# Two transformer blocks on one core: the feed-forwards' high-weight products in one pass of 512 moving columns, with the low half copied by ScalarE and summed by VectorE

## The chip, the core and the metric

The kernel runs on one core of a Trainium2 chip, in one launch. The metric is the device time of that core in microseconds (us), the median of the runs. TensorE does the products; PSUM is its output memory, in banks of 512 float32 columns.

## What is computed

The input is a sequence of 256 tokens of width 1024, all in float32. Two blocks follow each other. The first has a mixer (differential attention and a gated linear recurrence), a feed-forward with a convolution, and a gated embedding; the second has a feed-forward, a mixer with two attentions, and a feed-forward, with scales and shifts from a conditioning vector `c` (the "modulation", a product of `silu(c)` with a matrix of 1024 x 9216). The three feed-forwards have a hidden width of 2816:

```
def conv_glu(h, w_gate, w_up, conv_w, conv_b, w_down):     # first
    a = h @ w_gate
    u = h @ w_up
    ...
    return (jax.nn.gelu(c, approximate=False) * u) @ w_down

def swiglu(h, w1, w3, w2):                                 # second and third
    return (jax.nn.silu(h @ w1) * (h @ w3)) @ w2
```

Here `c` is `a` convolved over three neighbouring tokens, per channel.

## The kernel before

**Split products.** Every weight and every activation is split in two: a high part, the value rounded to the format that TensorE multiplies, and a low part, the rest. A product is the sum of three: high weights times high activations, high weights times low activations, low weights times high activations. `whi` and `wlo` hold the weights' parts, `hh` and `hl` those of a feed-forward's input (8 tiles of 128 features by 256 tokens each), `oh` and `ol` those of its hidden vector.

**Chunks.** The weights come as 151 chunks of 1 MB (2048 columns on 128 partitions), in one order for all engines, through a ring of three buffers `raw`, `whi`, `wlo`. For chunk `b`, the DMA fills `raw`; ScalarE rounds it to `whi` (`hi`, L498) once the chunk three back is used; VectorE subtracts to get `wlo` (`lo`, L962); TensorE multiplies, and counts the semaphore `wt_used` up. `raw` is loaded again once `lo` has read it.

**A feed-forward** (`ffn`, on every engine; `f` is 0, 1 or 2) works in 11 pieces of 256 hidden channels. Piece 0's gate and up products stand ahead of the loop (`gemm_pair`). Then come ten steps `i` = 0 to 9, of three chunks each. On TensorE a step is: the gate product of piece `i+1` (`gemm`: 32 products with `whi`, alternately from `hh` and `hl`, L1761 and L1762, then 16 with `wlo`, L1766, each of 256 moving columns, all into one PSUM bank), the up product of piece `i+1` in the same way, and the down product of piece `i` (`down`), which needs that piece's hidden vector in its parts. In the last feed-forward `down` has tokens as rows and takes 24 products of 512 moving columns (L1778 to L1780). After the loop come piece 10's down product and the norm that follows. All matmuls into one bank accumulate.

**The other engines in a step.** ScalarE: `hi` of three chunks, the activation `gate` (L727), the rounding of the hidden vector `hidden_hi` (L732). VectorE, in this order: in the first feed-forward the convolution `conv` (six instructions, L1314 to L1316, from the gate's bank), `lo`, `hidden` (activation times the up bank, L1350), `lo`, a piece of the modulation's product (`ada_piece`, L1330 to L1342; in the second feed-forward it comes in two parts; in the third only for the first three pieces), `lo`, and `hidden_lo` (L1355), whose semaphore `flo_ready` lets the next `down` begin. The modulation's parts are summed over the partitions by small matmuls (`ada_fold`, L2098), which in the first two feed-forwards stand inside the last down product. Order on each engine is as written in the code; the engines meet by semaphores alone.

**The end.** In the last feed-forward the gain of the output is laid out as rows: VectorE writes `gdiag` (L1429), TensorE multiplies it by ones into `gate_rows` (L2135), ScalarE copies it (L717).

Of the kernel before, what the change touches and what calls it, by code (L numbers as in the profile page):

```python
# [133 lines left out]
def two_blocks(nc, A, out):  # L134
    with ExitStack() as ctx:
# [19 lines left out]
        hh = sb("hh", [KT, S], F32R)  # L155
        hl = sb("hl", [KT, S], F32R)
# [48 lines left out]
        accv = psA[:, :, :].rearrange("p a (b c) -> p (a b) c", b=2)  # L205

# [73 lines left out]
        ada_t, ada_parts = take(512), take(4 * 72)  # L280
        part_sum = adar[0].rearrange("p (a b) -> p a b", a=4)
# [205 lines left out]
        def _(act):  # L487
# [21 lines left out]
            def norm(m, need, shift, meanwhile=None, first=0):  # L509
# [17 lines left out]
                if m == 3:  # L527
                    act.wait_ge(sem("mean1_ready"), 1)
                    a_.activation(rootv[:, :], psS[:, 0:S], ACT.Ln, bias=eps).then_inc(sem("final_ln"), 1)
                    act.wait_ge(sem("final_ln"), 1)  # L530
                    a_.activation(rootv[:, :], rootv[:, :], ACT.Exp, scale=-0.5).then_inc(sem("final_ready"), 1)
# [181 lines left out]
            def gate_rows():  # L713

                for half in range(2):
                    act.wait_ge(sem("gate_rows"), half + 1)
                    a_.copy(grow[:, 512 * half:512 * half + 512], psX[:, 2 + half, :]).then_inc(sem("gate_rows_set"), 1)  # L717

            def ffn(b, f, before_last=None):

                def gate(i):

                    if f == 0:
                        act.wait_ge(sem("conv_ready"), i + 1)
                    else:
                        act.wait_ge(sem("wt_used"), b + 3 * i + (1 if isinstance(i, int) and i == 0 else 0))
                    a_.activation(f_g, f_t if f == 0 else psW[:, 0, :].rearrange("p (a s) -> p a s", a=2),  # L727
                                  ACT.Gelu if f == 0 else ACT.Silu).then_inc(sem("ge_ready"), 1)
# [26 lines left out]
                gate(0)  # L755
# [188 lines left out]
        def _(dve):  # L944
# [20 lines left out]
            def modulation(pieces, c0, c1):  # L965

                dve.wait_ge(sem("ada_fold"), pieces)
                link(v_.tensor_tensor(modT[:, c0:c1], psS[:, 256 + c0:256 + c1], colB("ada_b", c0, c1 - c0), ALU.add))
# [331 lines left out]
            upp = psW[:, 1, :].rearrange("p (a s) -> p a s", a=2)  # L1300

            def conv(f, nb_, i, first):

                dve.wait_ge(sem("wt_used"), nb_ + 1 + 3 * i)
                gatep = psW[:, 2 if first and isinstance(i, int) and i == 0 else 0, :].rearrange("p (a s) -> p a s", a=2)
                if first:
                    dve.wait_ge(sem("ge_ready"), FSTEP * f + i + first)
# [36 lines left out]
            def hidden(f, nb_, i, first):  # L1344
# [5 lines left out]
                v_.tensor_tensor(f_a, f_g, upp, ALU.mult).then_inc(sem("actf_ready"), 1)  # L1350
# [50 lines left out]
            def ffn(b, f, gate):  # L1401
# [23 lines left out]
                chain[0], chain[1], chain[2] = start + links * (FSTEP - 2), 0, 0  # L1425
                if f == 2:
# [4 lines left out]
                step(f, b, FSTEP - 2)  # L1431
# [319 lines left out]
        def _(pe):  # L1751
# [43 lines left out]

            def gemm_pair(b, banks, m, warm=0, between=None):
# [296 lines left out]
            def ada_fold(f):  # L2093
# [3 lines left out]
                for q in range(4):  # L2097
                    ins = pe.matmul(psS[32 * q:32 * q + 32, 256 + c0:256 + c1], cst("fold"), ada_parts[:, 4 * c0 + q:4 * c1:4],  # L2098
                                    start=True, stop=True, skip_group_check=True)
                ins.then_inc(sem("ada_fold"), 1)  # L2100

            def ffn(b, f, m, acc_free):


                if f == 2:
                    gemm_pair(b, [psW[:, 0, :], psW[:, 1, :]], m, 0)
# [3 lines left out]
                if f < 2:  # L2110
                    gemm_pair(b, [psW[:, 0, :], psW[:, 1, :]], m, 0)
# [12 lines left out]
                peel = (1, 0, ADA_TAIL)[f]  # L2124
                for i in range(peel):
                    step(i)
                if f == 2:
                    ada_fold(f)
# [3 lines left out]
                if f == 2:  # L2132
                    pe.wait_ge(sem("gate_diag"), KT)
                    for half in range(2):
                        pe.matmul(psX[:, 2 + half, :], ones[:, :], gdiag[:, half, :], start=True, stop=True).then_inc(sem("gate_rows"), 1)  # L2135
# [51 lines left out]
            gain_means(range(4, KT - 2))  # L2187
            for k in range(KT):
                if k == 3:
                    gain_means(range(KT - 2, KT)).then_inc(sem("mean_ready"), 1)  # L2190
                ins = pe.matmul(psS[:, 0:S], ones1k[:, :], nb2[:, k, :], start=(k == 0), stop=(k == KT - 1), skip_group_check=True)
# [239 lines left out]
```

## Time and profile before

| | us |
|---|---|
| median of 3 runs (lowest, highest) | 1021.03 (1020.36, 1022.39) |
| the profiled execution's own time | 1020.48 |
| its span | 1018.7 |
| TensorE busy, share of the span | 981.2, 96% |
| VectorE busy | 797.6, 78% |
| ScalarE busy | 497.8, 49% |
| DMA, mean over the span | 196 GB/s |

A time at a row's start is the start in us from the span's beginning, and the next number is how long it lasted. TensorE's matmuls overlap in the trace, since one begins before the one ahead has left the array, so the distance between starts is what one costs, not its length. On VectorE too an instruction's row reaches a little over the start of the next.

### The profile page before, as it was taken

Reading aid. Unit: us, or ns where it says so; the run is one execution under the profiler, and the core shown is the slowest. Engines: PE = TensorE matmul, PEld = TensorE weight load, DVE = VectorE, ACT = ScalarE, POOL = GpSimd, SP = SyncE. Lnnn points to the kernel's source line nnn. Section 1 sums busy time; section 2 is a strip of 40 time slices with the busy share of each in tenths; the row PEclk is TensorE's granted clock in tenths of the full one; section 3 lists DMA queues with packets and bytes.
Section 4 is the critical chain, followed back from the end, with each engine's and each line's share of the span. In section 5 each row is a group of like instructions: output and inputs, shape, how many; then the busy total and the mean of one; then the engine's idle time right before and its main releaser. Section 6 shows DMA issues by size and latency. Waiting matters only on the chain.

```text
span 1018.7 us, 18607 instructions
## 1 busy us (share of the span) xinstructions
PE 981.2 (96%) x7472; PEld 932.4 (92%) x7475; DVE 797.6 (78%) x1194; ACT 497.8 (49%) x595; POOL 5.4 (1%) x7
## 2 busy tenths in 40 slices
PE   6989979999999999999999998999999999999998
PEld 6989847899999999999999998988889999999997
DVE  6797984799989888799888888888975758644545
ACT  4788265543343445643434345646565563434341
POOL 1000000000000000000000000000000000000000
PEclk9989999999999999999999999999999999999999
DMA  7753321477777757379988875544333547756541
GB/s 237 233 178 124 125 83 56 161 239 243 252 259 235 252 202 248 125 259 329 322 313 293 312 247 125 172 159 125 124 125 124 179 152 236 255 170 196 175 165 42
DMA packets 163165, 199.92 MB, mean 196 GB/s; under 512 B 13232, under 2 KB 138154, under 8 KB 163114
## 3 DMA queue, kind: packets, MB, share of 16 engines
q1 hardware_dynamic: 163114, 199.20, 59.7%
q8 instruction: 37, 0.61, 0.2%
q14 instruction: 14, 0.11, 0.0%
HBM read 198.13 MB, written 1.05 MB: 196 GB/s over the span
## 4 chain that ended last, share of the span: by engine, by line
PE 67%; DVE 19%; ACT 5%; issue 4%; SPq 2%; DMA 2%; DVEq 0%; ACTq 0%
PE psX L1761 11%; PE psX L1766 11%; PE psX L1762 11%; DVE wlo L962 4%; PE psA L1761 3%; PE psA L1766 3%; PE psA L1762 3%; ACT whi L498 2%; PE psX L1771 2%; PE psX L1818 2%; PE psX L1772 2%; PE psX L1773 2%; PE psA L1778 2%; PE psA L1779 2%; PE psA L1780 2%
## 5 line engine op out<-in xcount | busy, mean ns | idle before, releaser
L962 DVE TENSOR_TENSOR wlo<-raw,whi 128x2048 fp32r<-128x2048 f32 x151 | 345.1, 2287 | 105.5 <-ACT whi L498 104.2
L498 ACT CAST whi<-raw 128x2048 fp32r<-128x2048 f32 x150 | 285.5, 1906 | 285.2 <-PE psX L1766 161.0
L1761 PE MATMUL psX<-hh,whi 128*128 128x256 f32 x1200 | 293.7, 286 | 1.0 <-ACT scr L599 1.0
L1762 PE MATMUL psX<-hl,whi 128*128 128x256 f32 x1200 | 292.0, 284 | 0.0
L1761 PEld LDWEIGHTS psX<-hh,whi 128*128 128x128 f32 x1200 | 231.1, 193 | 2.5 <-ACT scr L599 1.2
L1762 PEld LDWEIGHTS psX<-hl,whi 128*128 128x128 f32 x1200 | 231.5, 193 | 0.6 <-issue 0.2
L1766 PE MATMUL psX<-hh,wlo 128*128 128x256 f32 x1200 | 156.2, 283 | 0.0
L1766 PEld LDWEIGHTS psX<-hh,wlo 128*128 128x128 f32 x1200 | 149.4, 192 | 0.0
L1332 DVE SCALAR_TENSOR_TENSOR adacc<-scr,small,adacc 128x256 f32<-128x256 f32 (+1 forms) x175 | 105.4, 602 | 6.8 <-DMA scr<-in_ada_w 0.9
L1761 PE MATMUL psA<-oh,whi 128*128 128x256 f32 x320 | 77.7, 284 | 0.0
L1762 PE MATMUL psA<-ol,whi 128*128 128x256 f32 x320 | 77.7, 283 | 0.0
L1762 PEld LDWEIGHTS psA<-ol,whi 128*128 128x128 f32 x320 | 61.6, 192 | 0.0
L1761 PEld LDWEIGHTS psA<-oh,whi 128*128 128x128 f32 x320 | 61.5, 192 | 0.0
L1771 PE MATMUL psX<-hh,whi 128*128 128x256 f32 x200 | 60.2, 301 | 0.0
L1772 PE MATMUL psX<-hl,whi 128*128 128x256 f32 x200 | 56.6, 283 | 0.0
L1773 PE MATMUL psX<-hh,wlo 128*128 128x256 f32 x200 | 56.6, 283 | 0.0
L1808 PE MATMUL psX<-hh,whi 128*128 128x256 f32 x160 | 39.3, 287 | 5.1 <-ACT hh L525 3.4
L1766 PE MATMUL psA<-oh,wlo 128*128 128x256 f32 x320 | 41.7, 283 | 0.0
L1771 PEld LDWEIGHTS psX<-hh,whi 128*128 128x128 f32 x200 | 38.2, 191 | 3.1 <-issue 3.0
L1766 PEld LDWEIGHTS psA<-oh,wlo 128*128 128x128 f32 x320 | 39.8, 192 | 0.0
L1772 PEld LDWEIGHTS psX<-hl,whi 128*128 128x128 f32 x200 | 38.3, 191 | 1.2 <-issue 1.2
L1809 PE MATMUL psX<-hh,wlo 128*128 128x256 f32 x160 | 38.7, 283 | 0.0
(362 smaller groups left out, 1568.7 us busy)
## 6 DMA issues: line engine op xcount, KB each, us to landing
raw<-in_ffn_w SPq DMA_DIRECT2D x66, 1024.0 KB, 5.3
scr<-in_ada_w SPq DMA_DIRECT2D x36, 1024.0 KB, 7.4
raw<-in_w_in SPq DMA_DIRECT2D x33, 1024.0 KB, 5.4
raw<-in_w_ffn_gate SPq DMA_DIRECT2D x11, 1024.0 KB, 5.3
raw<-in_w_ffn_up SPq DMA_DIRECT2D x11, 1024.0 KB, 5.5
raw<-in_w_ffn_down SPq DMA_DIRECT2D x11, 1024.0 KB, 4.9
raw<-in_w_out SPq DMA_DIRECT2D x8, 1024.0 KB, 5.1
raw<-in_w_ple_gate SPq DMA_DIRECT2D x4, 1024.0 KB, 5.8
```

The costliest lines, as they stand in the source:

```text
L498: a_.copy(whi[b % 3][:, :], raw[b % 3][:, :]).then_inc(sem("hi_ready"), 1)
L962: v_.tensor_tensor(wlo[b % 3][:, :], raw[b % 3][:, :], whi[b % 3][:, :].bitcast(F32), ALU.subtract).then_inc(sem("lo_ready"), 1)
L1332: ins = v_.scalar_tensor_tensor(acc, w[:, k, :], c, acc, ALU.mult, ALU.add)
L1761: pe.matmul(dst, wh, xh, start=start, stop=False, skip_group_check=True)
L1762: pe.matmul(dst, wh, xl, start=False, stop=False, skip_group_check=True)
L1766: return pe.matmul(dst, w(kview(wlo[b % 3], kk)), xh, start=False, stop=stop, skip_group_check=True)
L1771: pe.matmul(dst, wh, xh, start=start, stop=False, skip_group_check=True)
L1772: pe.matmul(dst, wh, xl, start=False, stop=False, skip_group_check=True)
L1773: return pe.matmul(dst, wl, xh, start=False, stop=stop, skip_group_check=True)
L1778: pe.matmul(dst, xh, wh, start=start, stop=False, skip_group_check=True)
L1808: pe.matmul(dst, wh[:, k, P * t:P * t + P], hh[:, k, :], start=(k == 0 and t == 0), stop=False, skip_group_check=True)
L1809: pe.matmul(dst, wl[:, k, P * t:P * t + P], hh[:, k, :], start=False, stop=False, skip_group_check=True)
```

## The change

In the ten steps of each feed-forward, the 32 products of a gate or up chunk with `whi` become 16 products of 512 moving columns, for which `hh` and `hl` now lie side by side in one tile `hboth`. High and low activations go to two halves of a bank, so a chunk's output takes two banks (gate: 0 and 1 of `psX`, up: 2 and 3). ScalarE copies the low half of each to SBUF (`low_part`), and VectorE adds it to the other half (`gate_sum`, and a sum in `hidden`). The convolution reads the sum from SBUF. Piece 0's products stay as they were, in banks 2 and 3. The last `ada_fold` and the `gdiag` instructions move from the loop's start (TensorE) and from ahead of the last step (VectorE) to the last step and behind it, since their banks are now taken.

```
-        hh = sb("hh", [KT, S], F32R)
-        hl = sb("hl", [KT, S], F32R)
+        hboth = sb("hboth", [KT, 2, S], F32R)
+        hh, hl = hboth[:, :, 0, :], hboth[:, :, 1, :]
...
+        wide = psX[:, :, :].rearrange("p (n t) (x s) -> p n t x s", n=2, x=2)
...
 # ScalarE
+                def low_part(i, n, dst, done):
+                    act.wait_ge(sem("wt_used"), b + 3 * i + (4 if n == UP else 3))
+                    a_.copy(dst, wide[:, n, :, 1, :]).then_inc(sem(done), 1)
...
                 def step(i):
+                    low_part(i, GATE, f_low, "gate_low")
                     hi(b + 5, i)
                     act.wait_ge(sem("actf_ready"), FSTEP * f + i + 1)
                     gate(i + 1)
+                    low_part(i, UP, f_up, "up_low")
...
 # VectorE
+            def gate_sum(f, i):
+                dve.wait_ge(sem("gate_low"), (FSTEP - 1) * f + i + 1)
+                dve.wait_ge(sem("ge_ready"), FSTEP * f + i + 1)
+                v_.tensor_tensor(f_sum, wide[:, GATE, :, 0, :], f_low, ALU.add).then_inc(sem("gate_sum"), 1)
...
-                v_.tensor_tensor(f_a, f_g, upp, ALU.mult).then_inc(sem("actf_ready"), 1)
+                if first:
+                    dve.wait_ge(sem("up_low"), (FSTEP - 1) * f + i + 1)
+                    v_.tensor_tensor(f_up, wide[:, UP, :, 0, :], f_up, ALU.add).then_inc(sem("up_sum"), 1)
+                    dve.wait_ge(sem("up_sum"), (FSTEP - 1) * f + i + 1)
+                v_.tensor_tensor(f_a, f_g, f_up if first else upp, ALU.mult).then_inc(sem("actf_ready"), 1)
...
             def step(f, b, i):
+                gate_sum(f, i)
                 if f == 0:
                     conv(f, b + 2, i, 1)
...
+                step(f, b, FSTEP - 2)
                 if f == 2:
                     half_gate(f)
...
-                step(f, b, FSTEP - 2)
...
 # TensorE
+            def gemm_wide(b, n, i):
+                have_hi(b, i)
+                for t in range(2):
+                    for k in range(KT):
+                        pe.matmul(psX[:, 2 * n + t, :], kview(whi[b % 3], KT)[:, k, P * t:P * t + P],
+                                  hboth[:, k, :, :].rearrange("p x s -> p (x s)"), start=(k == 0), stop=False, skip_group_check=True)
+                have(b, i)
+                for t in range(2):
+                    for k in range(KT):
+                        ins = low1(psX[:, 2 * n + t, 0:S], b, KT, lambda w: w[:, k, P * t:P * t + P], hh[:, k, :], k == KT - 1)
+                ins.then_inc(sem("wt_used"), 1)
...
                     if f or not isinstance(i, int) or i:
-                        pe.wait_ge(sem("ge_ready" if f else "conv_ready"), FSTEP * f + i + 1)
-                    gemm(b + 2, psW[:, 2 if f == 0 and isinstance(i, int) and i == 0 else 0, :], hh, hl, i)
+                        pe.wait_ge(sem("gate_sum"), (FSTEP - 1) * f + i)
+                    gemm_wide(b + 2, GATE, i)
                     pe.wait_ge(sem("actf_ready"), FSTEP * f + i + 1)
-                    gemm(b + 3, psW[:, 1, :], hh, hl, i)
+                    gemm_wide(b + 3, UP, i)
+                    if f == 2 and isinstance(i, int) and i == FSTEP - 2:
+                        pe.wait_ge(sem("gate_sum"), (FSTEP - 1) * f + i + 1)
+                        ada_fold(f)
                     down(b + 4, i, f, 1)
```

The loop of the first feed-forward on VectorE began, before, with the convolution out of PSUM:

```order
L1314 TENSOR_SCALAR scr<-psX,colsA 128x256
L952 ISA
L1315 ISA
L1315 SCALAR_TENSOR_TENSOR scr<-psX,colsA,scr 128x255
L952 REGISTER_ALU
L1316 ISA
L1316 SCALAR_TENSOR_TENSOR scr<-psX,colsA,scr 128x255
...
L962 TENSOR_TENSOR wlo<-raw,whi 128x2048
L1346 REGISTER_ALU
L1347 REGISTER_ALU
L1350 TENSOR_TENSOR scr<-scr,psX 128x512
```

The same place after it (`ISA` and `REGISTER_ALU` rows are address and counter arithmetic of the loop):

```order
L1324 TENSOR_TENSOR scr<-psX,scr 128x512
L1340 ISA
L1340 REGISTER_ALU
L1340 TENSOR_SCALAR scr<-scr,colsA 128x256
L970 ISA
L1341 ISA
L1341 SCALAR_TENSOR_TENSOR scr<-scr,colsA 128x255
...
L980 TENSOR_TENSOR wlo<-raw,whi 128x2048
L1372 REGISTER_ALU
L1373 REGISTER_ALU
L1378 TENSOR_TENSOR scr<-psX,scr 128x512
L1380 TENSOR_TENSOR scr<-scr 128x512
```

One addition of 128x512 stands ahead of the convolution (L1324, the gate's sum), with address arithmetic between the two, and one ahead of `hidden` (L1378, the up sum), with nothing between it and the product L1380. The convolution's source is now `scr`, in SBUF.

On ScalarE the same loop was, before, a rounding, the activation, two roundings, and the hidden vector's:

```order
L497 ISA
L498 CAST whi<-raw 128x2048
L737 REGISTER_ALU
L724 REGISTER_ALU
L727 ACTIVATE scr<-scr 128x512
L497 REGISTER_ALU
L498 CAST whi<-raw 128x2048
```

and is now

```order
L744 COPY scr<-psX 128x512
L498 ISA
L501 CAST whi<-raw 128x2048
L754 REGISTER_ALU
L736 REGISTER_ALU
L739 ACTIVATE scr<-scr 128x512
L743 REGISTER_ALU
L744 COPY scr<-psX 128x512
L501 CAST whi<-raw 128x2048
```

The two copies (L744) stand ahead of the first and of the second rounding of weights.

## Rows read from the trace of the kernel before

**Rows 1.** Windows of one step, one per feed-forward: window, length, busy time by engine, clock, DMA

```profile
265.96:283.24 17.28, 17.28 (x146) 17.28 (x146) 16.07 (x24) 6.76 (x5) 0.00 (x0) 1.00 0.79 263
...
498.43:515.71 17.28, 17.28 (x146) 17.28 (x146) 14.95 (x16) 6.74 (x5) 0.00 (x0) 1.00 0.89 299
...
909.59:926.57 16.98, 16.98 (x122) 16.02 (x122) 8.16 (x6) 6.73 (x5) 0.00 (x0) 1.00 0.58 185
```

**Rows 2.** Chain of the end: the low-weight products that close a gate and an up chunk

```profile
277.48 1.92 PE psX L1766 x16
283.24 1.92 PE psX L1766 x16
```

**Rows 3.** Timeline of TensorE, last feed-forward: the first of 24 products in a down chunk

```profile
917.10 0.40 PE L1778 MATMUL psA<-whi,oh 128*128 128x512 f32 x1
```

**Rows 4.** Timeline of VectorE, one step of the first feed-forward

```profile
247.61 0.69 DVE L1355 TENSOR_TENSOR ol<-scr,oh 128x512 fp32r<-128x512 f32 x1
248.22 0.54 DVE L1314 TENSOR_SCALAR scr<-psX,colsA 128x256 f32<-128x256 f32 x1
248.91 0.48 DVE L1315 SCALAR_TENSOR_TENSOR scr<-psX,colsA,scr 128x255 f32<-128x255 f32 x1 [0.16 <-DVE scr L1314]
...
251.67 2.28 DVE L962 TENSOR_TENSOR wlo<-raw,whi 128x2048 fp32r<-128x2048 f32 x1
253.87 0.68 DVE L1350 TENSOR_TENSOR scr<-scr,psX 128x512 f32<-128x512 f32 x1
...
256.67 0.34 DVE L1330 TENSOR_SCALAR adacc<-scr,small 128x256 f32<-128x256 f32 x1
257.05 3.61 DVE L1332 SCALAR_TENSOR_TENSOR adacc<-scr,small,adacc 128x256 f32<-128x256 f32 x7
...
261.64 2.28 DVE L962 TENSOR_TENSOR wlo<-raw,whi 128x2048 fp32r<-128x2048 f32 x1
```

**Rows 5.** The same timeline: first instruction of steps 0, 4 and 9, last of step 0

```profile
216.07 0.54 DVE L1314 TENSOR_SCALAR scr<-psX,colsA 128x256 f32<-128x256 f32 x1
...
231.09 0.68 DVE L1355 TENSOR_TENSOR ol<-scr,oh 128x512 fp32r<-128x512 f32 x1
...
280.67 0.54 DVE L1314 TENSOR_SCALAR scr<-psX,colsA 128x256 f32<-128x256 f32 x1
...
366.24 0.54 DVE L1314 TENSOR_SCALAR scr<-psX,colsA 128x256 f32<-128x256 f32 x1
```

**Rows 6.** Chain of the end: the up product ahead of step 1's down product

```profile
231.40 1.92 PE psX L1766 x16
```

**Rows 7.** Chain of the end, close of the first feed-forward: last modulation load, its fold

```profile
366.16 8.79 DMA scr<-in_ada_w
...
379.96 0.27 PE psX L2098 x8
```

**Rows 8.** Timeline of ScalarE, first feed-forward: the activation; last feed-forward: a copy

```profile
235.25 0.63 ACT L727 ACTIVATE scr<-scr 128x512 f32<-128x512 f32 x1 [5.76 <-DVE scr L1316]
...
1008.53 0.58 ACT L717 COPY scr<-psX 128x512 f32<-128x512 f32 x1 [4.98 <-PE psX L2135]
```

**Rows 9.** Timeline of ScalarE, second feed-forward: the rounding released by gate product 1

```profile
442.79 1.91 ACT L498 CAST whi<-raw 128x2048 fp32r<-128x2048 f32 x1 [1.34 <-PE psX L1766]
```

**Rows 10.** Timeline of VectorE, second feed-forward: first instruction of steps 0, 1 and 2

```profile
448.00 2.29 DVE L962 TENSOR_TENSOR wlo<-raw,whi 128x2048 fp32r<-128x2048 f32 x1
...
464.17 2.29 DVE L962 TENSOR_TENSOR wlo<-raw,whi 128x2048 fp32r<-128x2048 f32 x1
...
479.32 2.29 DVE L962 TENSOR_TENSOR wlo<-raw,whi 128x2048 fp32r<-128x2048 f32 x1
```

**Rows 11.** Chain of the end, close of the second feed-forward: last gate product used, fold

```profile
598.36 1.91 ACT whi L498
...
611.87 0.35 PE psX L2098 x8
```

**Rows 12.** Timeline of VectorE, last feed-forward: the eight `gdiag` instructions

```profile
995.84 1.66 DVE L1429 TENSOR_SCALAR scr<-con,modT 128x128 f32<-128x128 f32 x8
```

More of the change, by code:

```diff
@@ L280, in two_blocks @@
         ada_t, ada_parts = take(512), take(4 * 72)
+        f_low, f_up, f_sum = take(2, S), take(2, S), take(2, S)
         part_sum = adar[0].rearrange("p (a b) -> p a b", a=4)
@@ L528, in norm @@
                     act.wait_ge(sem("mean1_ready"), 1)
-                    a_.activation(rootv[:, :], psS[:, 0:S], ACT.Ln, bias=eps).then_inc(sem("final_ln"), 1)
+                    a_.activation(rootv[:, :], psX[:, 0, 0:S], ACT.Ln, bias=eps).then_inc(sem("final_ln"), 1)
                     act.wait_ge(sem("final_ln"), 1)
@@ L716, in gate_rows, with first_gate @@
                     act.wait_ge(sem("gate_rows"), half + 1)
-                    a_.copy(grow[:, 512 * half:512 * half + 512], psX[:, 2 + half, :]).then_inc(sem("gate_rows_set"), 1)
+                    a_.copy(grow[:, 512 * half:512 * half + 512], psX[:, half, :]).then_inc(sem("gate_rows_set"), 1)
             def ffn(b, f, before_last=None):
+                def first_gate():
+                    if f == 0:
+                        act.wait_ge(sem("conv_ready"), 1)
+                    else:
+                        act.wait_ge(sem("wt_used"), b + 1)
+                    a_.activation(f_g, f_t if f == 0 else psX[:, 2, :].rearrange("p (a s) -> p a s", a=2),
+                                  ACT.Gelu if f == 0 else ACT.Silu).then_inc(sem("ge_ready"), 1)
                 def gate(i):
@@ L725, in gate @@
                     else:
-                        act.wait_ge(sem("wt_used"), b + 3 * i + (1 if isinstance(i, int) and i == 0 else 0))
-                    a_.activation(f_g, f_t if f == 0 else psW[:, 0, :].rearrange("p (a s) -> p a s", a=2),
-                                  ACT.Gelu if f == 0 else ACT.Silu).then_inc(sem("ge_ready"), 1)
+                        act.wait_ge(sem("gate_sum"), (FSTEP - 1) * f + i)
+                    a_.activation(f_g, f_t if f == 0 else f_sum, ACT.Gelu if f == 0 else ACT.Silu).then_inc(sem("ge_ready"), 1)
+                def low_part(i, n, dst, done):
+                    act.wait_ge(sem("wt_used"), b + 3 * i + (4 if n == UP else 3))
+                    a_.copy(dst, wide[:, n, :, 1, :]).then_inc(sem(done), 1)
                 def hidden_hi(i, q=0):
@@ L754, in ffn @@
                     hi(b + 3)
-                gate(0)
+                first_gate()
                 if f:
@@ L1297, in _ @@
             v_.tensor_tensor(xT[:, 7, :], xT[:, 7, :], psW[:, 1, 0:S], ALU.add).then_inc(sem("x_ready"), 1)
-            upp = psW[:, 1, :].rearrange("p (a s) -> p a s", a=2)
+            upp = psX[:, 3, :].rearrange("p (a s) -> p a s", a=2)
+            def gate_sum(f, i):
+                dve.wait_ge(sem("gate_low"), (FSTEP - 1) * f + i + 1)
+                dve.wait_ge(sem("ge_ready"), FSTEP * f + i + 1)
+                v_.tensor_tensor(f_sum, wide[:, GATE, :, 0, :], f_low, ALU.add).then_inc(sem("gate_sum"), 1)
             def conv(f, nb_, i, first):
-                dve.wait_ge(sem("wt_used"), nb_ + 1 + 3 * i)
-                gatep = psW[:, 2 if first and isinstance(i, int) and i == 0 else 0, :].rearrange("p (a s) -> p a s", a=2)
                 if first:
-                    dve.wait_ge(sem("ge_ready"), FSTEP * f + i + first)
+                    dve.wait_ge(sem("gate_sum"), (FSTEP - 1) * f + i + 1)
+                    gatep = f_sum
+                else:
+                    dve.wait_ge(sem("wt_used"), nb_ + 1 + 3 * i)
+                    gatep = psX[:, 2, :].rearrange("p (a s) -> p a s", a=2)
                 for t in range(2):
@@ L2097, in ada_fold @@
                 for q in range(4):
-                    ins = pe.matmul(psS[32 * q:32 * q + 32, 256 + c0:256 + c1], cst("fold"), ada_parts[:, 4 * c0 + q:4 * c1:4],
+                    ins = pe.matmul((psX[:, 0, :] if f == 2 else psS)[32 * q:32 * q + 32, 256 + c0:256 + c1], cst("fold"), ada_parts[:, 4 * c0 + q:4 * c1:4],
                                     start=True, stop=True, skip_group_check=True)
@@ L2134, in ffn @@
                     for half in range(2):
-                        pe.matmul(psX[:, 2 + half, :], ones[:, :], gdiag[:, half, :], start=True, stop=True).then_inc(sem("gate_rows"), 1)
+                        pe.matmul(psX[:, half, :], ones[:, :], gdiag[:, half, :], start=True, stop=True).then_inc(sem("gate_rows"), 1)
                 have(b + 32)
@@ L2187, in _ @@
             gain_means(range(4, KT - 2))
+            pe.wait_ge(sem("pg_sig"), 4)
             for k in range(KT):
```

13 lines of the change are left out of this document (6 added, 7 removed).

## The prediction

> **What bounds the kernel now.** I read the windows of one step in each feed-forward first [rows 1]. In all three TensorE is busy for the whole window, at a granted clock of 1.00, its upper level of 2.4 GHz; a step is 17.28 us in the first two and 16.98 in the last. VectorE is what differs: 16.07 us busy in the first feed-forward, 14.95 in the second, 8.16 in the third. ScalarE has 6.8. So TensorE sets the pace everywhere, with room on VectorE that is thin in the first, modest in the second and wide in the third. The second view is VectorE's timeline in the first feed-forward. Step 2 begins with the convolution at 248.22 [rows 4] and step 4 at 280.67 [rows 5]: 32.45 for two, 16.23 each. There is no wait on another engine in it, only gaps of 0.16 between dependent instructions whose address is worked out between them [rows 4]. VectorE is still working off a delay there, at 17.28 - 16.23 = 1.05 us a step. The delay comes from the beginning: step 0's last instruction, which gives the hidden vector's low part, ends at 231.77 [rows 5], and TensorE needs it at 233.32, when up product 2 ends [rows 6]. That leaves 1.55 us.
>
> **TensorE's part.** Gate and up chunks end 5.76 us apart [rows 2]; 48 products of 256 columns, so 0.120 each. In the last feed-forward a step of 16.98 less two such chunks leaves 5.46 for 24 products of 512 columns [rows 1, 3]: 0.2275 each. A changed chunk has 16 of either, 3.64 + 1.92 = 5.56, which is 0.20 less. There are 3 x 10 x 2 = 60 such chunks, so 12.0 us of TensorE's work goes. A step would take 16.88 in the first two feed-forwards and 16.58 in the last. The bounds on a 512-column product are 0.213 (its columns at the granted clock and nothing else) and 0.240 (two of 256). I take 0.2275, since it was measured on the same shape with the weights changed each time.
>
> The Trainium skill, page "TensorE: Matmul & The Clock Gate", section "Wait — 56ns, not 53.3ns?", gives a start-to-start distance of columns ÷ 2.4 GHz plus 2.5 ns: 109.2 ns for 256 columns and 215.8 for 512, and so 2.5 ns saved per pair, 2.4 us over the 960 pairs. The rows, at 120 and 227.5, lie about 11 ns above it at both sizes and so don't agree with it on the saving either, which they put at 12.5 ns a pair.
>
> **VectorE's part.** Two additions of 128x512 enter each step. The nearest row is L1350, 0.68 long; what follows it can begin 0.60 after it where it doesn't depend on it (L1355 to the next, 247.61 to 248.22) [rows 4]. The gate's sum is followed by a dependent instruction with address arithmetic between: 0.68 + 0.16 = 0.84. The up sum is followed by a dependent one without: 0.68 + 0.04 = 0.72, the 0.04 being what lies between L1330 and L1332 beyond the first's length [rows 4]. The convolution's first instruction, twice a step, goes from 0.54 (from PSUM) to 0.34 or 0.35 (L1330, from SBUF), its other four from 0.48 to about 0.49 (3.61 for seven) [rows 4]: -0.38 + 0.04. Together VectorE's step becomes 16.23 + 0.84 + 0.72 - 0.34 = 17.45. That is more than the 16.88 that TensorE now needs, and more than the 17.28 it needed before. The lower bound is both additions at 0.60: 17.09, still above 16.88.
>
> **First feed-forward.** VectorE becomes its bound. Step 0 stands ahead of the loop, with addresses fixed: it began at 216.07 and handed over at 231.09 + 0.60 = 231.69 [rows 5], 15.62 long; now plus 0.72 + 0.72 - 0.34 = 16.72, so step 1 starts at 232.79. The start at 216.07 doesn't move, as what lies ahead of it on VectorE is unchanged and not waiting for TensorE's loop. TensorE comes to down product 1 0.80 earlier, at 232.5, and VectorE 1.1 later, at 232.9: the 1.55 us is gone at once. From there each step takes 17.45, with a TensorE wait of some 0.57 ahead of `down`, for `hidden_lo`. Step 9 starts at 232.79 + 8 x 17.45 = 372.4 against 366.24 [rows 5]: 6.15 later. The close is a chain of its own: the last load for the modulation goes out at 366.16, just before, after the `lo` that ends step 8, lands after 8.79, is worked through, and its fold follows at 379.96 [rows 7]. It begins with VectorE's step 8 and moves with it. In step 9 VectorE's work ahead of that load ends, by the lengths above, at about 373.6, and the load lands at 374.95, so the 1.1 us that step 9 grows by still fits and adds nothing. **+6.15** (+3.0 with the lower bound of the additions).
>
> **Second feed-forward.** Here VectorE's own step is 479.32 - 464.17 = 15.15 [rows 10]. The gate's sum is followed by an independent `lo`, so 0.60 + 0.72: 16.47, under 16.88. TensorE keeps the pace, if VectorE's late start allows: gate product 1 ends at 442.8 [rows 9] and step 0 starts at 448.0 [rows 10], 5.2 behind. With 0.41 gained per step that is down to under 2 us at step 9. There `lo` waits for the rounding anyway, which now follows the copy of the gate's low half. So 19 chunks ahead of the last gate product give -3.8. Behind it comes the close, 13.51 from the rounding at 598.36 to the fold at 611.87 [rows 11], a chain through rounding, `lo`, sum, product and the modulation's last part; it grows by the copy, 0.58 as for L717 [rows 8], and the up sum, 0.72: +1.3. **-2.5**.
>
> **Third feed-forward.** VectorE is idle half the time [rows 1] and stays ahead. 20 chunks give **-4.0**. The moved work: after the last up product TensorE has the fold (some 0.3) and 5.46 of down product [rows 1], in which VectorE does copy wait, sum, product, rounding wait and low part (0.6 + 0.7 + 0.7 + 0.7 + 0.7 = 3.4), two small ones (0.4) and the eight `gdiag` (1.66) [rows 12]: 5.5 against 5.8, hidden by 0.3. Without that cover it would cost the 2 us of the last two terms.
>
> **ScalarE** has the room, but its order matters in the first feed-forward. With VectorE's step starting at s, the convolution ends at s + 4.0. Then come activation 0.63, copy 0.58 [rows 8], rounding 1.91, 0.1 of handing over: s + 7.2. VectorE wants that rounding at s + 0.84, plus 3.45 - 0.34 for the convolution (248.22 to 251.67 before) and 2.20 for `lo` [rows 4], plus 1.32 for the up sum and the product: s + 7.47. It just fits.
>
> **The sum.** 6.15 - 2.5 - 4.0 = -0.35 on the profiled execution's 1020.48: 1020.1. The median of three is 0.55 above that one, so 1020.7. What moves within 0.2% (2.0 us) can't be told from no change here.
>
> **The rivals.**
> *The additions cost less.* If both hide their hand-over, at 0.60 each, the first feed-forward loses 3.0: 3.0 - 2.5 - 4.0 = -3.5, 1017.5. For it: the next instruction's wait might overlap; against it: dependent instructions nowhere in rows 4 do better than length plus 0.03.
> *TensorE stays the bound everywhere.* All 60 chunks count, -12.0, less the two closes, about 2: 1011. VectorE's step in the first feed-forward would have to be under 16.88, two additions in 1.0 us together. No row allows it.
> *ScalarE's copies hold VectorE up* (slower). The copies read halves of two banks; if one takes over 0.8 us instead of 0.58, the rounding behind it comes after s + 7.47, and `lo` waits in all steps of the first feed-forward. At 1.2 us that is 0.4 x 8 = +3.2, and a little in the second's close: 1024.5. Against it: the whole-bank copy at 0.58.
> *A 512-column product saves nearly nothing* (slower). The array would take the columns back to back and hide the second weight load already, so that the 0.0125 of a pair is not per product but peculiar to the down chunks. Then the first costs +6.15, the second 1.3 - 0.8, the third -0.8: +5.9, 1026.9; this is what the page's 2.5 ns would make of it. At 0.240 it is 1028.5.
> *It saves more.* At 0.213 a chunk gives 0.43, the third -8.6, the second only -2.8, VectorE then being its bound too: 1015.8.
>
> **Chances.** My forecast 0.55, whose own spread (0.1 us on VectorE's step is 0.8 in the end, the closes 0.8, 512 columns a few tenths) is 1018.2 to 1023.2. Cheaper additions 0.17, TensorE bound throughout 0.04, copies late 0.10, no saving on 512 columns 0.07, more saving 0.07. Range: 1016.8 to 1024.5. Left out are below it the case with TensorE bound and most of that with more saving, above it that without saving and half of that with late copies: 0.04 + 0.05 + 0.07 + 0.04. Faster by over 0.2%: 0.05 out of the forecast's 0.55, plus 0.17 + 0.04 + 0.07, less 0.02 of the cheaper additions that stay within the bound: 0.31. Slower: 0.04 out of the forecast's, plus 0.10 + 0.07: 0.21. Same: the rest, 0.48.
>
> **What would show it.** Windows of a step: the first feed-forward at 17.4 to 17.5 with TensorE idle ahead of `down` and released by `hidden_lo`; the second at 16.9, the third at 16.6, TensorE full. VectorE without waits in the first. The fold of the first 6 us later. Wide products 0.2275 apart. The gate's sum 0.84 ahead of the convolution, whose first instruction takes 0.35. Wrong would be: a VectorE step of 17.0 or less in the first feed-forward, TensorE steps of 17.2 in the last, or waits for ScalarE's copies.

## The result, and the profile after

The changed kernel takes 1024.33 us (median of 20 runs), the kernel before 1021.31 beside it: ratio 1.0029, with a 95% interval of 1.0022 to 1.0037. It is slower by 3.0 us, a little beyond the 0.2% that I had called no change; I had forecast -0.35. The time lies inside the stated range (1016.8 to 1024.5), but above the forecast's own spread (1018.2 to 1023.2); what lies above that spread had been kept for late copies on ScalarE, which did not come, so that is luck. The profiled execution took 1023.62 us, with a span of 1021.8 against 1018.7.

The windows of one step per feed-forward, as in [rows 1]:

```profile
266.50:284.18 17.68, 17.11 (x112) 15.64 (x112) 16.31 (x24) 7.64 (x7) 0.00 (x0) 1.00 0.73 237
498.43:515.32 16.89, 16.89 (x114) 15.60 (x113) 16.43 (x19) 7.86 (x7) 0.00 (x0) 1.00 0.91 310
909.59:926.17 16.58, 16.58 (x90) 14.35 (x89) 9.56 (x8) 7.75 (x7) 0.00 (x0) 1.00 0.59 190
```

A row gives the window, its length, the busy time of TensorE's products, of its weight loads, of VectorE, ScalarE and GpSimd, and then TensorE's granted clock, the DMA share and GB/s. TensorE is still busy for the whole window in the second and third, and those steps fell by 0.39 and 0.40. In the first the step grew from 17.28 to 17.68, and TensorE is busy for 17.11 of it. The chain of the end in the second feed-forward, which answers to [rows 2], has a wide product group (L1832) and the low weights' (L1797):

```profile
495.72 3.65 PE psX L1832 x16
499.37 1.91 PE psX L1797 x16
501.28 3.65 PE psX L1832 x16
...
512.61 3.65 PE psX L1832 x16
```

3.65 / 16 = 0.228 per wide product, a chunk is 5.56, and a step 512.61 - 495.72 = 16.89. VectorE's timeline in the first feed-forward answers to [rows 4]: it begins with the gate's sum.

```profile
249.13 0.68 DVE L1324 TENSOR_TENSOR scr<-psX,scr 128x512 f32<-128x512 f32 x1
250.08 0.42 DVE L1340 TENSOR_SCALAR scr<-scr,colsA 128x256 f32<-128x256 f32 x1 [0.27 <-DVE scr L1324]
250.66 0.48 DVE L1341 SCALAR_TENSOR_TENSOR scr<-scr,colsA 128x255 f32<-128x255 f32 x1 [0.16 <-DVE scr L1340]
...
253.30 2.29 DVE L980 TENSOR_TENSOR wlo<-raw,whi 128x2048 fp32r<-128x2048 f32 x1
255.50 0.68 DVE L1378 TENSOR_TENSOR scr<-psX,scr 128x512 f32<-128x512 f32 x1
256.21 0.69 DVE L1380 TENSOR_TENSOR scr<-scr 128x512 f32<-128x512 f32 x1
...
355.18 0.68 DVE L1324 TENSOR_TENSOR scr<-psX,scr 128x512 f32<-128x512 f32 x1
```

Six steps take 355.18 - 249.13 = 106.05, so 17.68 each, and nothing in them waits for another engine. TensorE does, by its list of waits (us in total, times, the longest):

```profile
PE psA L1792 <- DVE ol L1385: 5.1, 9, 0.6
PE psX L2142 <- DVE scr L1368: 4.4, 2, 2.4
...
PE psA L1802 <- DVE ol L1385: 2.4, 1, 2.4
```

The nine waits of 0.6 are those ahead of `down` for `hidden_lo`. The other two rows belong to the closes of the first and second feed-forward: 2.4 for the last `hidden_lo` and 2.4 for the fold in the first, 2.0 for the fold in the second. In the kernel before, TensorE waited 1.1 for the two folds together and had no wait for `hidden_lo` at these places. TensorE's windows of 2 us at the two closes (after the busy time, the granted clock):

```profile
382.00:384.00 2.00, 1.83 (x16) 1.00 0.54 190
384.00:386.00 2.00, 0.00 (x0) 1.00 0.00 0
386.00:388.00 2.00, 1.80 (x17) 0.70 0.03 8
388.00:390.00 2.00, 2.00 (x11) 0.50 0.00 0
390.00:392.00 2.00, 2.00 (x16) 0.95 0.20 45
...
616.00:618.00 2.00, 0.58 (x10) 1.00 0.00 0
618.00:620.00 2.00, 2.00 (x15) 0.73 0.01 4
620.00:622.00 2.00, 2.00 (x11) 0.50 0.00 0
```

Behind the waits the clock fell to its lower level, 1.2 GHz, for some 3 us, and the products stood 0.21 apart where they had been 0.12. In the windows of the same places of before, 374 to 384 and 606 to 616, it stayed at 1.00. What that costs is read off the chain, from a fold (L2142, and L2098 before) to the next group of 32 products. Before:

```profile
402.04 3.84 PE psX L1818 x32
...
630.25 3.84 PE psX L1818 x32
832.75 3.84 PE psX L1818 x32
```

and after:

```profile
386.20 0.27 PE psX L2142 x8
...
409.76 3.84 PE psX L1862 x32
...
617.42 0.35 PE psX L2142 x8
...
637.28 3.84 PE psX L1862 x32
839.79 3.84 PE psX L1862 x32
```

With the folds of [rows 7, 11] at 379.96 and 611.87, the stretch behind the first grew from 22.08 to 23.56, that behind the second from 18.38 to 19.86: 1.48 each. The whole difference of the two spans is then:

| stretch | before | after | change |
|---|---|---|---|
| ahead of step 0 in the first feed-forward | 216.07 | 214.59 | -1.48 |
| from there to the first fold | 163.89 | 171.61 | +7.72 |
| first fold to the 32 products | 22.08 | 23.56 | +1.48 |
| from there to the second fold (step 0 to the close) | 209.83 | 207.66 | -2.17 |
| second fold to the 32 products | 18.38 | 19.86 | +1.48 |
| between the feed-forwards | 202.50 | 202.51 | 0.0 |
| last 32 products to the end | 185.95 | 182.01 | -3.94 |

They add up to +3.1. The first row is no work of the change (nothing ahead of the first feed-forward was made shorter), and it varies from trace to trace, as the control below shows. The clock differs there too: ahead of the first feed-forward, in windows of 2 us, the clock is at 0.50 for 13.7 us in all in the trace of before (between 64 and 72, 140 and 144, 152 and 158) and for 10.2 us in that of the changed kernel.

### The profile page after: what moved, and what is told of

The parts are those of the page before. It is cut to its first block, busy times and chain, and to the rows that moved or that the text cites. A ratio compares the mean times of both kernels' runs of the same rounds, so it can differ in the third digit from the quotient of the medians.

```text
span 1021.8 us, 16948 instructions
## 1 busy us (share of the span) xinstructions
PE 973.4 (95%) x6512; PEld 883.6 (86%) x6515; DVE 833.6 (82%) x1254; ACT 527.6 (52%) x655; POOL 5.1 (0%) x7
## 3 DMA queue, kind: packets, MB, share of 16 engines
q1 hardware_dynamic: 163114, 199.20, 59.7%
HBM read 198.13 MB, written 1.05 MB: 195 GB/s over the span
## 4 chain that ended last, share of the span: by engine, by line
PE 52%; DVE 30%; issue 9%; ACT 5%; SPq 2%; DMA 1%; DVEq 1%; ACTq 0%
PE psX L1832 14%; PE psX L1797 8%; DVE wlo L980 7%; DVE adacc L1358 4%; PE psX L1802 2%; PE psA L1792 2%; PE psA L1797 2%; PE psA L1793 2%; PE psA L1809 2%; PE psA L1810 2%; PE psX L1803 2%; PE psX L1804 2%; PE psA L1811 2%; ACT whi L501 2%; PE psX L1852 2%
## 5 line engine op out<-in xcount | busy, mean ns | idle before, releaser
L1832 PE MATMUL psX<-hboth,whi 128*128 128x512 f32 x960 | 228.9, 391 | 0.0
L1832 PEld LDWEIGHTS psX<-hboth,whi 128*128 128x128 f32 x960 | 177.1, 188 | 34.8
L1797 PEld LDWEIGHTS psX<-hboth,wlo 128*128 128x128 f32 x1200 | 153.0, 191 | 4.7
L1797 PE MATMUL psX<-hboth,wlo 128*128 128x256 f32 x1200 | 155.7, 283 | 0.0
L744 ACT COPY scr<-psX 128x512 f32<-128x512 f32 x60 | 35.0, 583 | 111.5 <-PE psX L1797 111.5
L739 ACT ACTIVATE scr<-scr 128x512 f32<-128x512 f32 x30 | 19.0, 632 | 99.7 <-DVE scr L1342 76.1
L1802 PE MATMUL psX<-hboth,whi 128*128 128x256 f32 x200 | 60.2, 301 | 0.0
L1792 PE MATMUL psX<-hboth,whi 128*128 128x256 f32 x240 | 59.8, 290 | 0.3 <-ACT scr L602 0.3
L1793 PE MATMUL psX<-hboth,whi 128*128 128x256 f32 x240 | 58.4, 283 | 0.0
L1803 PE MATMUL psX<-hboth,whi 128*128 128x256 f32 x200 | 56.5, 282 | 0.0
L1804 PE MATMUL psX<-hboth,wlo 128*128 128x256 f32 x200 | 56.5, 282 | 0.0
L1792 PEld LDWEIGHTS psX<-hboth,whi 128*128 128x128 f32 x240 | 46.2, 193 | 1.4 <-DVE scr L1534 0.6
L1793 PEld LDWEIGHTS psX<-hboth,whi 128*128 128x128 f32 x240 | 46.2, 193 | 0.3 <-issue 0.2
L1852 PE MATMUL psX<-hboth,whi 128*128 128x256 f32 x160 | 39.3, 287 | 5.1 <-ACT hboth L528 3.4
L1797 PE MATMUL psA<-oh,wlo 128*128 128x256 f32 x320 | 41.7, 283 | 0.0
```

Source lines behind the costliest of these rows:

```text
L744: a_.copy(dst, wide[:, n, :, 1, :]).then_inc(sem(done), 1)
L1792: pe.matmul(dst, wh, xh, start=start, stop=False, skip_group_check=True)
L1793: pe.matmul(dst, wh, xl, start=False, stop=False, skip_group_check=True)
L1797: return pe.matmul(dst, w(kview(wlo[b % 3], kk)), xh, start=False, stop=stop, skip_group_check=True)
L1802: pe.matmul(dst, wh, xh, start=start, stop=False, skip_group_check=True)
L1803: pe.matmul(dst, wh, xl, start=False, stop=False, skip_group_check=True)
```

## The experiments

Theory A is the one that the traces suggest: the wide products save what they should, VectorE's longer step in the first feed-forward costs more, and each close adds a wait after which the clock falls. The rivals differ from run to run and stand in the expectations.

**One feed-forward at a time.** Three kernels keep the change only in some feed-forwards; the others compute gate and up with three products of 256 columns and read PSUM directly. For the last two:

```
+        WIDE = (1, 2)
...
-                    low_part(i, GATE, f_low, "gate_low")
+                    if f in WIDE:
+                        low_part(i, GATE, f_low, "gate_low")
...
-                gate_sum(f, i)
+                if f in WIDE:
+                    gate_sum(f, i)
```

> The wide products only in the second and third feed-forward; the first is as before the change (32 products of 256 columns, no copies, no sums; its gate and up in banks 0 and 1). Theory A (VectorE became the bound of the first feed-forward, which costs 7.7 us up to its last fold, and 1.5 us more follow from TensorE's clock falling in the wait): both go, 2.2 and 3.9 us of gain stay, less 1.5 for the clock in the second's close: 4.6 us under the kernel before, ratio 0.9955. Rival B (the copies and sums cost about the same in every feed-forward, and the gain on TensorE is what is small): a third of the loss is gone, the time is within 2 us of the changed kernel's, ratio 1.001 to 1.003.

Measured: 1012.87 against 1018.51, ratio 0.9947 (0.9934 to 0.9959). With `WIDE = (0,)`:

> The wide products only in the first feed-forward; the other two as before the change. Theory A: 7.7 us up to the fold and 1.5 us of slower clock behind it, 9.2 us over the kernel before, ratio 1.009, and TensorE's products at 0.21 us each behind the last fold of the first feed-forward only. Rival B: about a third of the change's 3 us, ratio 1.001. If the slower clock hangs on the whole kernel's load and not on the wait, it is not seen here or moves elsewhere.

Measured: 1026.50 against 1018.51, ratio 1.0089 (1.0076 to 1.0102), so 8 to 9 us slower. With `WIDE = (2,)`:

> The wide products only in the third feed-forward, where VectorE is idle half the time and no close with a fold stands inside. Theory A: the plain gain of 20 chunks at 0.20 us, 3.9 us under the kernel before, ratio 0.9962; with the first experiment it says what the second feed-forward brings by itself (0.7 us). Rival B: within 1 us of before.

Measured: 1013.24, ratio 0.9951 (0.9938 to 0.9964). So the loss is in the first feed-forward and only there, and the last one alone gives nearly all the gain. In the traces the last takes 181.94, 185.98 and 181.93 us from its 32 products to the end, so 4.0 less wherever it is wide and nothing where it isn't. The second gives nothing that the times can tell (0.9947 beside 0.9951). In the trace of the first of these three kernels its loop and close save 2.2, but the clock falls twice behind its fold, which takes back more than that.

```profile
606.00:608.00 2.00, 1.65 (x19) 1.00 0.03 8
608.00:610.00 2.00, 2.00 (x12) 0.50 0.00 0
610.00:612.00 2.00, 2.00 (x12) 0.65 0.00 0
...
618.00:620.00 2.00, 1.71 (x8) 0.56 0.97 285
620.00:622.00 2.00, 2.00 (x12) 0.59 0.65 228
```

From the fold at 606.35 to the 32 products at 627.68 it is 21.33, 2.95 more than before, which is twice 1.48. The first fall follows TensorE's wait of 2.0 for the fold, the second a wait of 2.2 for the input of the next products, which ScalarE rounds. That second wait stands at this place in all twelve traces, that of the kernel before among them, and the clock fell behind it in two: in this one and in that with 8 products of zeros below. In the second kernel the clock fell too, at the first feed-forward's close, but earlier:

```profile
380.00:382.00 2.00, 0.99 (x5) 0.78 1.03 361
382.00:384.00 2.00, 2.00 (x11) 0.50 0.24 83
384.00:386.00 2.00, 1.14 (x15) 0.87 0.00 0
```

Its fold is at 385.76, and the stretch behind it takes 22.08, as before. There the slower products lay ahead of a wait for VectorE, which hid them. So a fall costs 0 or 1.5 us, by where it lies, and two cost 3.

**The clock alone.** The changed kernel, with products of zeros into a free PSUM bank in the places where TensorE waits at the closes (9 ahead of the last `down`, 9 ahead of the first fold, 12 ahead of the second). They add work and no result.

```
+                def keep_busy(n):
+                    for _w in range(n):
+                        pe.matmul(psX[:, 0, :], zeros[:, :], zeros[:, 0:1].broadcast_to([P, 512]), start=True, stop=True, skip_group_check=True)
...
+                        keep_busy((9, 12)[f])
```

> The changed kernel with products of zeros (512 columns, bf16, into a bank that is free) in TensorE's waits at the close of the first feed-forward (9 ahead of the last down product, 9 ahead of the fold) and of the second (12 ahead of the fold); nothing else is changed and nothing waits for them. Theory A says that the wait lets TensorE's granted clock fall, and that some 18 products behind each fold then take 0.21 instead of 0.12 us: with the engine kept busy the clock stays at 1.00 and 3.0 us come back, ratio to before about 1.000. Rival C (those products are slow because of what VectorE and ScalarE do at the same time): they stay at 0.21 us, and the time is that of the changed kernel or a little more, ratio 1.003.

Measured: 1019.07 against 1018.51, ratio 1.0008 (0.9996 to 1.002), against 1.0029 (1.0022 to 1.0037) without them. The windows at its close:

```profile
382.00:384.00 2.00, 1.77 (x9) 1.00 0.00 0
384.00:386.00 2.00, 1.77 (x21) 1.00 0.00 0
386.00:388.00 2.00, 2.00 (x18) 1.00 0.00 0
```

The clock stays at 2.4 GHz. From the fold at 384.23 to the 32 products at 406.30 it is 22.07 again, and behind the second fold 18.31, so both losses of 1.5 are gone. The timed executions agree: the mean of their granted clocks is 0.9953 over these twelve and 0.9905 over the twenty of the changed kernel without zeros. The second fold itself comes 0.6 later, since 12 products outlast the wait. The first feed-forward is as long as without them (185.01 from VectorE's first convolution to the fold, against 185.04), so the clock isn't what makes that one long.

**The kernel before, once more**, unchanged, as a control for the start:

> The kernel before, once more, for its profile. In the profiles of the changed kernel and its relatives the first feed-forward's low-part products begin 1.5 to 3.6 us earlier than in that of before (200.7), though nothing ahead of them was changed but the place of two tiles. If that is chance of the execution (the first loads, the clock's moments), this profile has it between 197 and 200; if the tiles' place does it, it has 200.7 again. The stretches behind it should be as before to 0.3 us: 179.3 to the first fold, 178.7 from the second pair to the second fold, 186 from the last pair to the end.

Its one timed execution took 1018.11 beside 1017.78 for the kernel before. The 32 products ahead of its first feed-forward begin at 198.04; in the trace from which the rows of the prediction come they begin at 200.68. Each stretch behind them is as long as there to 0.2 us. So a single trace's start moves by 2.6 us with no change in the code. In the ten other kernels, with the change in whole or in part, it lay between 195.04 and 199.20. The clock's falls ahead of it go along with that: 13.7 us at 0.50 in the trace that starts at 200.68, 10.2 in this control, 3.4 in the one that starts at 195.04.

**The best of both.** The change in the last two feed-forwards, with 12 products of zeros ahead of the second fold:

> Wide products in the second and third feed-forward only, with 12 products of zeros ahead of the second's fold, where in the run without them the clock fell to 1.2 GHz and 3 us went. Theory A: the clock stays, the time is 1.5 to 3 us under that of the same kernel without them, ratio to before 0.992 to 0.9935. If the slow products have another reason: no change, 0.9947.

Measured: 1011.76 against 1017.78, ratio 0.9937 (0.9924 to 0.9951). The stretch behind the fold is 18.32, so both falls are gone in the trace; but the interval overlaps that of the kernel without the zeros, 0.9934 to 0.9959. The same with 8 products instead of 12:

> Wide products in the last two feed-forwards and 8 instead of 12 products of zeros ahead of the second's fold. With 12 the fold came 0.6 us later than without, as they outlasted the wait; with 8 it should come as without (176.6 behind the pair), with the clock still at 1.00: 0.6 us under the one with 12, ratio 0.993. If 8 are too few to keep the clock, 1.5 to 3 us are lost behind the fold, ratio 0.995.

Measured: 1012.52 against 1018.65, ratio 0.9946 (0.9933 to 0.9959). With 8 the fold comes as without zeros, 207.66 behind the 32 products (396.61 to 604.27), and no fall follows it. But one follows the wait of 2.2 further on:

```profile
616.00:618.00 2.00, 2.00 (x12) 0.50 0.99 319
618.00:620.00 2.00, 2.00 (x14) 0.73 0.53 186
```

From the fold to the 32 products at 624.14 it is 19.87, 1.5 more than before. Whether four more products of zeros, which end some 8 us ahead of that wait, would have kept that fall away is not shown, with one trace of each. That the zeros pay in this form of the kernel is not shown by the times either.

**One addition instead of two.** In the first feed-forward only the up chunk is wide:

```
+        WIDE = (1, 2)
+        WU = (0, 1, 2)
...
+                    if f in WU:
+                        low_part(i, UP, f_up, "up_low")
```

> As the changed kernel, but in the first feed-forward only the up chunks are wide; its gate product and convolution are as before. VectorE's step there is then 16.23 + 0.72 = 16.95, TensorE's 17.28 - 0.20 = 17.08. Theory A (the close hangs on VectorE, which works off its delay from the beginning more slowly): VectorE's step 9 begins 1.8 us later than before though TensorE is still the bound of a step, so 1.8 - 0.7 - 3.9 = 2.8 us under before, ratio 0.9972, worse than without any wide products there (0.9947). Rival D (what counts is which engine has the longer step): the first feed-forward gains 2 us, 6.6 us under before, ratio 0.9935.

Measured: 1016.57 against 1017.78, ratio 0.999 (0.9981 to 0.9999). VectorE's steps begin here:

```profile
262.82 0.54 DVE L1351 TENSOR_SCALAR scr<-psX,colsA 128x256 f32<-128x256 f32 x1
...
279.78 0.54 DVE L1351 TENSOR_SCALAR scr<-psX,colsA 128x256 f32<-128x256 f32 x1
```

A step is 16.96, the 16.23 of before and 0.73 for the up sum, just as the prediction priced it. From VectorE's first convolution to the fold the first feed-forward takes 179.43, against 177.32 before, 2.1 more. So even one addition, with a step under the 17.28 of before, leaves VectorE late at the close, where TensorE waits 3.5 for the fold and the clock falls to 0.50 behind it. Both stretches behind the folds are 1.5 us longer again (23.58 and 19.85); the expectation had counted on nothing behind the first.

**Less work on VectorE.** The changed kernel, with 7 of the 8 multiplications left out of each piece of the modulation that is worked through in the first feed-forward (so the modulation isn't the reference's):

```
-                for k in range(ks):
+                for k in range(1 if r == 0 and ks == KT and u_first(u) else ks):
```

> The changed kernel, with seven of the eight multiplications of each modulation piece left out in the first feed-forward (its loads, transposes and sums stay, so the modulation's first 22 columns are not the reference's). That takes 3.6 us out of VectorE's step and nothing from the other engines. Theory A: the step of the first feed-forward falls from 17.68 to TensorE's 16.88, the wait for the hidden vector's low part goes, the fold comes 4.6 us earlier than in the kernel before, and with the other two feed-forwards the time is 9.2 us under before, ratio 0.991. Rival E (ScalarE's copies, or the wide products themselves, hold the first feed-forward at 17.6): it stays there, ratio 1.003.

Measured: 1008.15 against 1017.78, ratio 0.9898 (0.9883 to 0.9913). VectorE now waits for ScalarE, which follows TensorE:

```profile
254.02 2.29 DVE L980 TENSOR_TENSOR wlo<-raw,whi 128x2048 fp32r<-128x2048 f32 x1 [1.24 <-ACT whi L501]
...
258.26 0.69 DVE L1324 TENSOR_TENSOR scr<-psX,scr 128x512 f32<-128x512 f32 x1 [1.34 <-ACT scr L744]
```

The first feed-forward takes 174.93 from its 32 products to the fold, where the kernel before takes 179.28 and 179.48: -4.4 with both additions in it. TensorE's waits for `hidden_lo` are gone. This shows that what cost the time up to the fold was VectorE's load, and neither the copies nor the wide products.

**The additions on GpSimd.** ScalarE copies both halves out of PSUM, GpSimd adds, VectorE does neither sum:

```
+                    nc.gpsimd.tensor_tensor(f_sum, f_high, f_low, ALU.add).then_inc(sem("gate_sum"), 1)
...
+                    a_.copy(f_uphigh if n == UP else f_high, wide[:, n, :, 0, :]).then_inc(sem(done), 1)
```

> Wide products in all three feed-forwards, but ScalarE copies both halves of a chunk's output (two copies instead of one) and GpSimd, which has nothing to do there, adds them from SBUF; VectorE is left with the convolution and the product. VectorE's step in the first feed-forward then is about 16.1 us, under TensorE's 16.88. Theory A (the change lost on VectorE's step, and on nothing else in the steps): the first feed-forward gains 3.5 us up to its fold instead of losing 7.7, the second 2.7, the third 3.9, less 1.5 where the clock may fall: 8.6 us under before, ratio 0.9916. Rival F: GpSimd's additions take so long, or slow VectorE so much, that the wait only changes its name: steps of the first feed-forward above 17.3, ratio over 0.996.

Measured: 1033.77 against 1018.65, ratio 1.0153 (1.014 to 1.0166). This is the largest miss of all; what came is the expectation's rival F. GpSimd's timeline in the first feed-forward:

```profile
246.50 1.30 POOL L497 TENSOR_TENSOR scr<-scr 128x512 f32<-128x512 f32 x1 [7.80 <-ACT scr L758]
255.45 1.66 POOL L500 TENSOR_TENSOR scr<-scr 128x512 f32<-128x512 f32 x1 [7.65 <-ACT scr L758]
263.43 1.30 POOL L497 TENSOR_TENSOR scr<-scr 128x512 f32<-128x512 f32 x1 [6.32 <-ACT scr L758]
...
281.79 1.30 POOL L497 TENSOR_TENSOR scr<-scr 128x512 f32<-128x512 f32 x1 [6.34 <-ACT scr L758]
```

and VectorE's beside it:

```profile
246.62 3.33 DVE L994 TENSOR_TENSOR wlo<-raw,whi 128x2048 fp32r<-128x2048 f32 x1
...
257.24 0.69 DVE L1393 TENSOR_TENSOR scr<-scr 128x512 f32<-128x512 f32 x1 [1.29 <-POOL scr L500]
...
260.44 4.58 DVE L1373 SCALAR_TENSOR_TENSOR adacc<-scr,small,adacc 128x256 f32<-128x256 f32 x7
```

An addition takes 1.30 to 1.66 on GpSimd, against 0.68 on VectorE. The VectorE instruction that begins during it takes about 1.0 longer: `lo` 3.33 instead of 2.28, the seven multiplications 4.58 instead of 3.61. And the product waits 1.29 for the up sum, whose addition took 1.66 where it began beside a `lo`. VectorE gets rid of 1.67 and takes on 1.0 + 1.3, so its step is 281.79 - 263.43 = 18.36 instead of 17.68. The Trainium skill, "SBUF — State Buffer", section "SBUF: two separate sides", says that the two engines share a pair of ports, which the instruction that starts first holds to its end, and that a VectorE instruction with two SBUF inputs needs it against a GpSimd one that reads SBUF. The rows agree: both lengthened instructions have two tensor inputs in SBUF and begin after the addition. In the second feed-forward the lengthening is 0.7 for `lo` (3.02), and L1371, with one tensor input, took 1.52 where the changed kernel has 0.49, so it is not confined to instructions with two inputs. In the second feed-forward VectorE's step became 16.95, from 510.41 to 527.36 at its L1398, just above TensorE's 16.89; from the first fold to the second it took 233.90 us, in the changed kernel 617.42 - 386.20 = 231.22.

## Why the prediction was wrong

**TensorE's part: right.** 0.2275 per wide product and 5.56 per chunk were forecast; 0.228 and 5.56 were measured. The third feed-forward gave -3.94 for -4.0, and `gdiag` and the last sums were hidden as said. The rivals on 512 columns (nearly no saving, more saving) fall with that.

**VectorE's step: the mechanism right, a term too small.** "Together VectorE's step becomes 16.23 + 0.84 + 0.72 - 0.34 = 17.45" is the first step that failed. It is 17.68. The up sum was right (255.50 to 256.21, 0.71). The gate's sum to the convolution is 0.95 (249.13 to 250.08), where I had taken the gap of 0.16 from [rows 4]; it is 0.27, as more address arithmetic stands between the two; in step 9, whose addresses are fixed, the same two begin 0.72 apart (372.86 and 373.58). And the convolution's two instructions from SBUF take 0.41, where I took L1330's 0.35; that one reads other operands. The convolution went from 3.45 to 3.22 (250.08 to 253.30) instead of 3.11. So 0.11 + 0.11 = 0.22 a step, 1.8 us over eight. It explains the first feed-forward's +7.72 against +6.15, with 0.1 from step 0 and -0.4 from the close, where VectorE had waited 1.32 for the last load and now comes so late that it has landed.

**The closes: the step that was missing.** I had written of the first one that step 9's growth "still fits and adds nothing". For VectorE's chain that holds. But TensorE reached its waits earlier against VectorE than before. It waited twice 2.4 us there, and once 2.0 in the second close; its clock fell and the products behind ran 0.21 apart. That is +1.5 and +1.5 that no term of the sum held: the prediction counts the waits and takes the clock as 1.00 throughout. The run with the zeros shows it: same waits filled, clock at 1.00, both stretches back to 22.07 and 18.31. The Trainium skill, "TensorE: Matmul & The Clock Gate", section "HAM oscillation — how this bites in real kernels", shows a loop in which a wait for a DMA in each turn sends the array back to its lower clock, so that each next burst starts slow. These traces agree that a wait can do it (0.50 behind waits of 2.0 to 2.4 us), here with single waits, shorter than the page's; the prediction had not weighed it.

**Second feed-forward.** Loop and close together gave -2.17 for -2.5 forecast. From the 32 products to the low-weight products of the last gate chunk (596.35 before, 600.73 now) it is -3.34 for -3.8, and from there to the fold +1.17 for +1.3. A step gave its 0.39 (17.28 to 16.89); what is missing in the loop is one gap of 0.33 ahead of the first down product, which begins at 455.95, just behind the `hidden_lo` that it needs (455.12 to 455.81). The prediction had VectorE's late start there, but not this wait.

**The other rivals.** The copies on ScalarE held nothing up in the first feed-forward, since VectorE had no wait for them there. TensorE did not stay the bound. The additions were no cheaper than 0.68, and the hand-over behind the gate's sum was dearer.

**The sum.** Forecast 6.15 - 2.5 - 4.0 = -0.35. Measured 7.72 - 2.17 - 3.94 + 2 x 1.48 = +4.57, less the 1.48 by which this trace started earlier. So 1.6 of the miss is VectorE's step, 3.0 the clock, 0.4 the rest, and the start hid some of it.

**What stays open.** The times give the change +3.0 (+2.2 to +3.8), the stretches of the trace +4.6 without the start. In the last-two kernel it is -5.4 by the times and -3.2 by the stretches. A trace holds the falls that its one execution had, and these vary. In the last-two kernel the mean granted clock of the five timed executions, 0.9940, is that of the seventeen of the kernel before beside it, 0.9941. By that record they lost no more to the clock than the kernel before did, and so not the 2.95 that the trace lost behind the second fold; without these the stretches give -6.2. The twenty executions of the changed kernel have 0.9905, less than its trace (0.992), so they don't lose less to the clock than it did; the clocks of the kernel before beside them are not on record, but for its trace's 0.993, and why the times differ by only 3.0 stays open. So does what decides whether a fall follows a wait: behind waits of 2.0 at the second fold the clock fell in each of the four traces that have one, behind the 2.2 further on in two of twelve.

## What to carry to other kernels

Before work is moved from a full engine to one with room, compare the step of the second engine with the *new* step of the first, stretch by stretch: here the same edit is worth -4.0 where VectorE is half idle and +7.7 where it had 1 us. Where an engine's hand-over gets later, look at the stage's end too: TensorE's wait there costs itself and then, if the clock falls, 1.5 us more for each fall, unless a later wait covers it. And compare traces by stretches with the clock beside them, since two traces of the same kernel differed by 2.6 us in their start alone. The change is worth keeping in the last feed-forward, or in the last two: 0.9951 and 0.9947; with 12 products of zeros it was 0.9937, which their intervals can't tell apart.

## What the runs showed of the hardware that I had not expected

Waits of 2.0 to 2.4 us near the closes were enough for the granted clock to fall to 0.50 for about 3 us, though TensorE was busy for 95% of the span. It does not follow every such wait: behind one of 2.2 us that all twelve traces have, it came in two. Products of zeros in the waits at the closes kept the clock at 1.00 behind the folds. A GpSimd addition of 1.3 us lengthened the VectorE instruction that began during it by 0.7 to 1.05, so there it bought nothing: it took from VectorE more than the 0.68 that the addition costs there.
